# Moving four filler steps of TensorE from a block inversion to the recurrence that follows it

### What does this kernel compute?

```python
proj = rms_norm(x) @ w_in
q, k, v, p_rwkv, gates = split(proj)
o_att  = window_sink_attention(rope(q), rope(k), v) @ w_att_o
o_rwkv = rwkv7_time_mix(p_rwkv, ...) @ w_rwkv_o
h = x + (sigmoid(g_att) * o_att + sigmoid(g_rwkv) * o_rwkv) @ w_mix_out
h = h + memory_cross_attention(rms_norm(h), rms_norm(mem))
h = h + swiglu(rms_norm(h), w_ffn_in, w_ffn_out)

# inside rwkv7_time_mix, for each head (16 heads of 64), token after token:
sa = state @ a_t
state = state * w_t + sa b_t^T + v_t k_t^T
y = state @ r_t
```

### What does the change do?

The fills ahead of `z1` in levels 2 to 5 go from three to two; those ahead of `w3`, `u3` and `y` go from one to two, and those ahead of `yT` from four to five. The total, 108, stays. Through `used_before("w0")` and `used_before("w3")` the panels that take the joining buffers move too: from 81, 82, 91 and 92 to 79, 80, 89 and 90.

```diff
 for _l in range(1, LEVELS):
-    FILLS |= {f"x0_{_l}": 3, f"z0_{_l}": 2, f"z1_{_l}": 3, f"z2_{_l}": 2}
-FILLS |= {"u0": 1, "s0": 1, "w1": 2, "u1": 2, "s1": 2, "w2": 1, "u2": 2, "s2": 2, "w3": 1, "u3": 1, "y": 1, "yT": 4}
+    FILLS |= {f"x0_{_l}": 3, f"z0_{_l}": 2, f"z1_{_l}": 3 if _l == 1 else 2, f"z2_{_l}": 2}
+FILLS |= {"u0": 1, "s0": 1, "w1": 2, "u1": 2, "s1": 2, "w2": 1, "u2": 2, "s2": 2, "w3": 2, "u3": 2, "y": 2, "yT": 5}
```

### What does the profiler show before the change?

One profiled execution on the slowest core, in us unless ns is written; L12 is line 12 of the kernel. 1 busy time (PEld: TensorE's weight loads), 2 busy tenths in 40 slices (PEclk: granted clock), 3 DMA queues, 4 the chain that ended last, 5 costly groups with the idle time before them and its releaser, 6 DMA issues.

```text
span 812.8 us, 13654 instructions; the slowest of 8 cores (807.8 to 812.8 us)
## 1 busy us (share of the span) xinstructions
PE 703.3 (87%) x6062; PEld 391.5 (48%) x6062; DVE 237.2 (29%) x364; ACT 168.0 (21%) x279; POOL 48.0 (6%) x46
## 2 busy tenths in 40 slices
PE   5999999999999999979999999997666676756665
PEld 3877778545555665653348695442221222212121
DVE  3748946955413332114450331200000000000000
ACT  4474745031422111012110112210000000000000
POOL 0354422000000000000000000000000000000000
PEclk9999999999999999999999999999999999999999
DMA  9986666999699999999999999999999999999995
GB/s 268 339 249 173 178 180 192 309 333 297 185 308 308 331 337 344 337 308 318 343 344 345 335 332 347 342 344 329 341 342 345 337 339 342 342 343 331 345 350 191
DMA packets 44538, 249.97 MB, mean 308 GB/s; under 512 B 3968, under 2 KB 4096, under 8 KB 17984
## 3 DMA queue, kind: packets, MB, share of 16 engines
q1 hardware_dynamic: 43888, 246.14, 92.1%
q0 software_dynamic: 448, 2.88, 1.0%
q10 hardware_dynamic: 144, 0.08, 0.0%
HBM read 248.83 MB, written 0.26 MB: 306 GB/s over the span
## 4 chain that ended last, share of the span: by engine, by line
PE 59%; DMA 34%; DVE 4%; issue 1%; ACT 1%; SPq 0%; ACTq 0%; DVEq 0%
DMA ring<-in_panels 13%; PE st L513 12%; PE st L534 9%; PE st L473 7%; PE mb L561 7%; DMA ring<-in_out_panels 4%; DMA MTT<-in_panels 4%; DMA hn<-in_panels 4%; DMA kT<-in_panels 4%; DMA vecs<-in_out_panels 4%; PE st L953 4%; PE st L590 3%; PE st L592 2%; PE st L591 2%; PE st L705 2%
## 5 line engine op out<-in xcount | busy, mean ns | idle before, releaser
L534 PE MATMUL st<-ring,vecs 128*64 128x512 f32 x328 | 78.6, 606 | 31.1 <-DMA ring<-in_panels 31.1
L1742 DVE TENSOR_TENSOR chain<-st,vecs 128x256 f32<-128x256 f32 x11 | 4.7, 425 | 226.7 <-ACT vecs L1350 226.7
L513 PE MATMUL st<-ring,hn 128*64 128x512 f32 x248 | 67.4, 601 | 0.0
L534 PEld LDWEIGHTS st<-ring,vecs 128*64 128x64 f32 x328 | 22.7, 137 | 80.1 <-issue 47.7
L1040 ACT ACTIVATE by_tokens<-st,rs 128x512 f32<-128x512 f32 x23 | 15.8, 687 | 191.4 <-PE st L534 191.4
L473 PE MATMUL st<-hn,ring 128*128 128x256 f32 (+1 forms) x256 | 46.6, 345 | 9.6 <-DMA ring<-in_panels 8.8
L590 PE MATMUL st<-whi,xhi 128*128 128x512 f32 x128 | 51.3, 400 | 2.3 <-DVE wlo L1408 1.8
L592 PE MATMUL st<-wlo,xhi 128*128 128x512 f32 x128 | 49.9, 390 | 0.0
L591 PE MATMUL st<-whi,xlo 128*128 128x512 f32 x128 | 49.9, 390 | 0.0
L1079 ACT ACTIVATE whi<-ring 128x512 fp32r<-128x512 f32 x64 | 40.1, 631 | 43.2 <-PE st L592 41.5
L473 PEld LDWEIGHTS st<-hn,ring 128*128 128x128 f32 x256 | 40.9, 200 | 14.8 <-DMA ring<-in_panels 8.8
(11 more groups left out here) (363 smaller groups left out, 1026.0 us busy)
## 6 DMA issues: line engine op xcount, KB each, us to landing
ring<-in_panels SPq DMA_DIRECT2D x130, 1024.0 KB, 16.9
vecs<-in_panels SPq DMA_DIRECT2D x25, 1024.0 KB, 30.4
MTT<-in_panels SPq DMA_DIRECT2D x15, 1024.0 KB, 32.2
kT<-in_panels SPq DMA_DIRECT2D x10, 1024.0 KB, 26.0
vT<-in_panels SPq DMA_DIRECT2D x10, 1024.0 KB, 27.8
hn<-in_panels SPq DMA_DIRECT2D x10, 1024.0 KB, 33.5
ring<-in_out_panels SPq DMA_DIRECT2D x9, 1024.0 KB, 33.9
chain<-in_panels SPq DMA_DIRECT2D x5, 1024.0 KB, 12.3
```

Source lines behind the costliest of these rows:

```text
L513: last = mm(b[q, :], tokens(k), w[n][:, k % KW * NC:(k % KW + 1) * NC], start=k == 0, stop=k == kd - 1)
L534: last = mm(b[halves[k % 2], :], tokens(k), w[:, k % KW * NC:(k % KW + 1) * NC], start=k < 2, stop=k >= kd - 2)
```

### How long did it take before?

| | |
|---|---|
| median of 3 runs | 815.16 us (813.35 to 815.37) |
| profiled execution, its own time | 814.81 us |
| span of its slowest core | 812.8 us (others 807.8 to 812.6) |
| PE (TensorE matmul) busy | 703.3 us, 87% |
| DVE (VectorE) busy | 237.2 us, 29% |
| ACT (ScalarE) busy | 168.0 us, 21% |
| DMA queue q1 | 246.14 MB, 92.1% of 16 engines' span |
| chain that ended last | PE 59%, DMA 34%, DVE 4% |

### What was predicted before the run?

The prediction took the stream of weights to bound the kernel, with TensorE's own time counting little. Queue losses of 3.0 in place of 1.2 us added 1.8 us, giving 816.9 us, range 813.8 to 819.5.

### Faster or slower?

Change in run time: +1.2%.

| | before | after |
|---|---|---|
| median | 815.37 us (813.35 to 827.24, 5 runs) | 825.22 us (824.08 to 826.30, 5 runs) |
| ratio of the comparison | | 1.0118, 95% interval 1.0099 to 1.0138 |
| profiled execution, its own time | 814.81 us | 825.66 us |
| span of its slowest core | 812.8 us | 823.6 us |
| TensorE busy on it | 703.3 us | 721.7 us |

The kernel became 1.2% slower in this comparison. In each of the five executions after, two to four of the eight cores ran at a lower TensorE clock than the rest, which the comparison leaves out only where it shows between whole dies; the slowest core, and with it the time, is always one of those. The three executions of the kernel before ahead of the prediction lay at 813.35 to 815.37 us; the two beside the changed kernel took 818.53 and 827.24, the second of them longer than any of the five after.

The account below looks back on a forecast made before the run.

Parts of the forecast that it names:

- the sum: Whole kernel: two emptier queue points of about 1.5 us each, 3.0 in place of 1.2, add 1.8 us, giving 816.9 us.
- The range: Whole kernel: 813.8 to 819.5 us; chances faster by over 0.3% 0.08, within 0.3% 0.55, slower by over 0.3% 0.37.
- the queue's margin: Loads queued ahead of newly issued panels: some 4.5 us of work around 344.8 us before, near zero at 341.4 and 349.2.
- The end is set by the stream of weights: From 600 to 700 us TensorE is busy 67 of 100 us while the DMA queues move 341 GB/s at share 1.00.
- A fill (a filler step) costs 0.85 us and the inversion ends 3.4 us sooner: In the inversion: each fill costs TensorE about 0.85 us; four fewer bring its end 3.4 us forward.
- y is about 1 us earlier, what follows it about 0: After the inversion: four fills return at w3, u3, y and yT, leaving output y about 1 us earlier, what follows about 0.
- Pairs of panels issued at 314.5, 323.5, 331.5, 341.4 and 349.2 us: Weight loads: new issue times for pairs issued before at 315.9, 317.9, 327.0, 335.1 and 344.8 us.
- Queue loss of 3.0 in place of 1.2 us, never given back: Load queue: two emptier points of about 1.5 us each, where 1.2 us was lost before; nothing later gives them back.

### Why was the prediction wrong in its range and near on the queue?

The change was forecast at 816.9 us, within 813.8 to 819.5, and measured at 825.22 against 815.37. The main cause of the 825.22 us is the TensorE clock of some cores, which fell to 0.81 for some 160 us, and which the sum did not hold at all: in the profiled execution a core with the fall took 10.3 us longer than one without; what the change itself does is +2.2 us, and the sum said +1.8. Low below means a mean clock under 0.98.

- **The range: the step that failed.** It was drawn from the queue's margin alone and took the clock as it stood in the one trace of before, 0.99 to 1.00 on every core. In all five executions after, two to four cores had a mean clock of 0.96. In the profiled one, core 3 stood at 0.81 from 380 to 540 us and took 823.6 us, core 4 kept its clock and took 813.3. TensorE at 0.81 becomes the bound there, and the loads wait for it (198 GB/s against 342 at 500 to 520 us). The kernel before was not spared either: of its two executions beside the changed kernel one took 827.24 us, more than any of the five after. That the change brought this on was not borne out. In a second comparison, at another time, it took 816.43 us against 814.26 (ratio 1.0026, interval 1.0016 to 1.0037), with the clock whole in all 12 executions; in a third, on another chip than the second, cores were low in 8 of its 12 executions and in 17 of 29 of the kernel before. Why the clock falls stays open. The work seems to have a part, as with the two fills ahead of y moved behind it 6 of 12 executions had low cores, on the chip of the second comparison, where the kernel before had 0 of 23 and the change 0 of 12; but no run shows which part.
- **"The end is set by the stream of weights": right.** After the change core 4 is busy 65.95 of 100 us at 600 to 700 us with the queue at 340 GB/s.
- **A fill (a filler step) costs 0.85 us and the inversion ends 3.4 us sooner: right.** The first product of the recurrence behind it, w0, starts at 319.00 instead of 322.36 us on core 4.
- **"y is about 1 us earlier, what follows it about 0": the second half is wrong, and without effect.** On core 4 y's product begins 1.3 us earlier (357.23 instead of 358.57), but the rwkv_o projection behind it begins at 370.42 instead of 373.84 us. The gap within y's own product shrank from 2.27 to 0.78 us. Behind the longer gap, the granted clock of the kernel before fell on core 4 to the 1.2 GHz level, 0.62 as a mean over 364 to 368 us, and its fills there took longer; after the change it stayed at 1.00 there. That is some 1.5 us more, as an estimate from about 3 us at half the clock. TensorE keeps all 3.4 us and the kernel is no faster for it, as the stream sets the end.

```profile
360.00:364.00 4.00, 1.73 (x48) 1.65 (x46) 0.00 (x0) 0.00 (x0) 0.00 (x0) 0.95 0.96 326
364.00:368.00 4.00, 4.00 (x24) 1.70 (x23) 2.87 (x5) 0.00 (x0) 0.53 (x1) 0.62 1.03 340
...
373.84 0.64 PE L513 MATMUL st<-vecs,yq 128*64 128x512 f32 x1 [1.21 <-DVE yq L1666]
```

The same after the change:

```profile
364.00:368.00 4.00, 3.66 (x46) 1.79 (x44) 2.32 (x5) 0.21 (x1) 0.00 (x0) 1.00 1.06 342
...
370.42 1.94 PE L513 MATMUL st<-ring,yq 128*64 128x512 f32 x8 [1.21 <-DVE yq L1666]
```

- **Pairs of panels issued at 314.5, 323.5, 331.5, 341.4 and 349.2 us: right to 1.5 us.** On core 4 the trace has 314.1, 323.3, within the row that runs from there to 331.9, then 340.8 and 347.7 us.
- **Queue loss of 3.0 in place of 1.2 us, never given back: the net is near, both terms mis-sized.** Over 320 to 340 and 340 to 360 us, averaged over the cores, the kernel before moves 338 and 299 GB/s, the changed one 315 and 267 in the second comparison, where its clock is whole. Against 340 GB/s that is 2.5 us lost before and 5.8 after. Some 1.5 us came back by 400 us (332 and 345 GB/s where before had 313 and 338), where the prediction had nothing. That leaves 0.65 MB, 1.9 us, at 400 us, and the time says 2.2. The two errors, 3.3 us lost in place of 1.8 and 1.5 given back in place of 0, cancel, so the nearness of the sum is in part luck. That the taken fills do it, and not the added ones, was shown apart: with the four fills ahead of z1 taken and none added the cores with a whole clock took 2.6 us more than before, with fills only added 0.6 us less.

Of the clock, the Trainium skill, TensorE: Matmul & The Clock Gate, section Seeing it yourself, says that besides full and half clock there is a third state of 13/16, or 0.81, which it puts down to a limit on the peak current of a die under dense matmuls on its cores. The level agrees with the 0.81 of the windows, and TensorE on core 3 was busy without a break ahead of the fall, as core 4 was, which kept its clock. The same passage has it take the whole die; here all four cores of a die were low in the profiled execution, but only cores 2 and 3 of theirs in another of the same five, and core 3 was back at 1.00 from 540 us with TensorE still busy 4.00 of 4.00 us. By that passage a kernel with dense work on all cores would be at 0.81 as a rule; the 35 executions of the two kernels in the second comparison, with a mean clock of 0.987 or more on every core, speak against counting on it.

### What carries over to other kernels?

Where a stream of loads sets the end, a filler step of TensorE is also a release of buffers: taking one out early costs no engine time and may still starve the queue, so work out the issue times of the loads and not only the engine's waits. A slot order that is computed from the places of the steps has to move with them: the steps moved without it cost 3.3 us, with it 2.2. Moved by itself it cost 2.8. Look at the clock of each core before explaining a ratio: one trace with full clocks is no bound for the next execution, and a second comparison told the 2 us of the change from the 8 of the clock.

### What did the runs show of the hardware?

- Cores lose clock in pairs, 0 with 1, 2 with 3, 4 with 5, 6 with 7: in all 88 pairs with a mean clock under 0.98 the mean clocks of the two cores differ by at most 0.008, 0.957 and 0.962 for instance, while the other pair of the die can stand at 0.998. At a mean of 0.96 the slower core of a pair of the kernel before took 828.6 to 836.1 us, where the cores with a whole clock took 817.7 in the mean; some executions had cores with means of 0.81 to 0.88 and took 880 to 891 us, with the kernel before as well (887.74).
- Chips differ with the clock whole: the kernel before took 812.4 to 815.6 us on one, and 820.1 to 825.1 us in its undisturbed executions on another.
- The queue loses rate before it is empty. On core 4 of the kernel before, the panels issued at 336.29 and 336.66 us took 9.8 and 11.9 us to land, and the next pair was issued at 346.00. So two or three loads were on their way at 344 to 348 us, and the core moved 258 GB/s at a share of 0.77:

```profile
344.00:348.00 4.00, 4.00 (x75) 2.48 (x73) 0.69 (x1) 0.04 (x1) 0.00 (x0) 1.00 0.77 258
348.00:352.00 4.00, 4.00 (x74) 2.52 (x74) 0.12 (x1) 0.56 (x1) 0.00 (x0) 1.00 0.90 313
```

- A gap in which TensorE waits for nothing that the trace shows stood within one product (y) in both kernels, 2.27 us before and 0.78 after:

```profile
363.26 0.21 PE L895 MATMUL mb<-hn,chain 64*64 64x64 f32 x1 [2.27 <-issue]
```

```profile
360.50 0.21 PE L894 MATMUL mb<-chain 64*64 64x64 f32 x1 [0.78 <-issue]
```

No run here isolates what it waits for. In the kernel before its length differs from core to core: 3.10 us on core 2, 2.55 on core 6, 0.21 on core 1. On cores 2, 4 and 6 the granted clock stood at 0.50, the 1.2 GHz level, at 364 to 366 us, right behind the gap, and on core 1 it stayed at 1.00.
